# The summed log forget gates join the attention scores as two rounded rows

### What does this kernel compute?

```python
cum = jnp.cumsum(log_f, axis=-1)
...
s = jnp.einsum('bhtd,bhsd->bhts', qb, kb).astype(jnp.float32) * scale
s = s + cum[:, :, q0:end, None] - cum[:, :, None, :end]
s = jnp.where(kpos <= qpos, s, -jnp.inf)
p = jax.nn.softmax(s, axis=-1).astype(v.dtype)
```

### What does the change do?

The negated sums are split in two: nch is nct rounded to float32r, ncl is nct less nch, written as float32r. Two DMAs lay them out on two partitions of ncrow, and the matmul takes two rows of ones and two rows of sums, all of them float32r. Three VectorE operations come in behind nct. The semaphore counts that the transfer, and TensorE ahead of the first score, wait for go up to match.

```diff
--- before.py
+++ after.py
@@ -128,7 +128,7 @@
     oaT = at("oaT", [P, KT, 2, S], r1, F32R)
     x_in = at("x_in", [P, TT, D], r1)
     xT = at("xT", [P, KT, S], r1)
-    ncrow = at("ncrow", [1, FH, S], r1)
+    ncrow = at("ncrow", [2, FH, S], r1, F32R)
     xn = at("xn", [P, TT, D], r1 + 16384)
     rm = region(KT * S * 4)
     fq = at("fq", [P, 4, S], rm)
@@ -162,6 +162,8 @@
     ab = at("ab", [CH, S], gt + 7168)
     gl = at("gl", [RANK + 1, S], gt + 8192)
     nct = at("nct", [FH, S], gt + 7168)
+    nch = at("nch", [FH, S], gt + 5120, F32R)
+    ncl = at("ncl", [FH, S], gt + 6144, F32R)
     tri = at("tri", [P, P], gt + 9216)
     tri16 = at("tri16", [P, P], gt + 9728)
     fm = at("fm", [P, 3 * P], gt + 10240)
@@ -180,6 +182,7 @@
     rt = at("rt", [P, TT, NB], rb + 4096)
     ident = new("ident", [P, P])
     ones = new("ones", [P, P])
+    ones_r = at("ones_r", [2, P], gt + 4096, F32R)
     rmask = region(2 * P * 4)
     mhi = at("mhi", [P, P], rmask)
     mlo = at("mlo", [P, P], rmask + P * 4)
@@ -467,8 +470,9 @@
 
             norm_pow(0)
 
-            pool.wait_ge(s_fcd, 2)
-            nc.gpsimd.dma_start(ncrow[0:1, :, :], nct[:]).then_inc(s_rowcum, 16)
+            pool.wait_ge(s_fcd, 4)
+            nc.gpsimd.dma_start(ncrow[0:1, :, :], nch[:]).then_inc(s_rowcum, 16)
+            nc.gpsimd.dma_start(ncrow[1:2, :, :], ncl[:]).then_inc(s_rowcum, 16)
             for ag in range(8, 13):
                 fold(ag)
             for h in range(4):
@@ -1031,6 +1035,13 @@
                               ).then_inc(s_fcd, 1)
                 V.tensor_scalar(nct[:], ps[6][0:FH, 0:S], -1.0, None, ALU.mult).then_inc(s_fcd, 1)
 
+                dve.wait_ge(s_ones, 1)
+                V.tensor_copy(ones_r[:], ones[0:2, :])
+                dve.wait_ge(s_fcd, 2)
+                V.tensor_copy(nch[:], nct[:]).then_inc(s_fcd, 1)
+                dve.wait_ge(s_fcd, 3)
+                V.tensor_tensor(ncl[:], nct[:], nch[:].bitcast(F32), ALU.subtract).then_inc(s_fcd, 1)
+
             halves = (slice(0, P), slice(P, 3 * P))
 
             def fox_scores(n):
@@ -1478,14 +1489,15 @@
                     pe.wait_ge(s_bk[bank(("fq", n // 4), 0)], emptied(("fq", n // 4)))
                     pe.wait_ge(s_bk[bank(("fq", n // 4), 1)], emptied(("fq", n // 4)))
                 if n == 0:
-                    pe.wait_ge(s_rowcum, 16)
+                    pe.wait_ge(s_rowcum, 32)
+                    pe.wait_ge(s_fcd, 4)
                     pe.wait_ge(s_btd, 4)
                 else:
                     pe.wait_ge(s_S, n * 2)
                 for b, (c0, keys) in enumerate(((0, P), (P, S))):
                     T.matmul(ps[4][:, c0:c0 + keys], fq[:, j, b * P:b * P + P], fk[:, j, 0:keys],
                              start=True, stop=False)
-                    i = T.matmul(ps[4][:, c0:c0 + keys], ones[0:1, :], ncrow[0:1, n, 0:keys],
+                    i = T.matmul(ps[4][:, c0:c0 + keys], ones_r[:], ncrow[:, n, 0:keys],
                                  start=False, stop=True)
                 i.then_inc(s_qk, 1)
```

### What did one profiled run look like?

How to read it: one execution, slowest core, us unless ns; L and a number is a source line. 1 busy time by engine, 2 the same in 40 slices (tenths; PEclk the granted TensorE clock), 3 DMA queues, 4 the chain that set the end, 5 groups by cost and what they waited for, 6 DMA issues and landing times.

```text
span 1972.5 us, 21764 instructions
## 1 busy us (share of the span) xinstructions
PE 1898.7 (96%) x8483; PEld 1501.3 (76%) x8483; DVE 1184.9 (60%) x1442; ACT 840.3 (43%) x1050; POOL 32.5 (2%) x48
## 2 busy tenths in 40 slices
PE   7889999999998999999999998899999999999997
PEld 1167778788776877878888777788888888888885
DVE  5655556555665765655665667785555555555554
ACT  3145544535444544434434434444344444434443
POOL 1000000000000000000000000000000000000000
PEclk9989999999998999999999999899999999999999
DMA  9976786897888887788789778586666666666663
GB/s 356 387 229 166 177 227 211 188 209 199 234 203 191 245 195 217 237 232 243 249 235 225 232 259 266 174 286 215 194 190 188 188 194 187 183 196 190 188 183 127
DMA packets 232295, 428.89 MB, mean 217 GB/s; under 512 B 17833, under 2 KB 34265, under 8 KB 231554
## 3 DMA queue, kind: packets, MB, share of 16 engines
q1 hardware_dynamic: 231056, 421.89, 74.1%
q10 hardware_dynamic: 1106, 5.60, 0.7%
q0 software_dynamic: 32, 0.02, 0.0%
HBM read 425.34 MB, written 2.10 MB: 217 GB/s over the span
## 4 chain that ended last, share of the span: by engine, by line
PE 40%; issue 34%; DMA 15%; DVE 7%; ACT 4%; POOL 0%; SPq 0%; POOLq 0%; ACTq 0%; DVEq 0%
PE ps L1392 33%; DMA raw<-in_w_in 6%; ACT whi L540 3%; DVE wlo L952 3%; DMA first<-in_w_ada 2%; DMA raw<-in_w_ff 2%; DMA raw<-in_w_out 2%; DVE acc L972 2%; DMA raw<-in_w_ada 1%; PE ps L1347 1%; DMA raw<-in_w_proj_gla 1%; PE ps L1488 1%; PE ps L1486 1%; DMA raw<-in_w_proj_fox 1%; PE ps L1540 1%
## 5 line engine op out<-in xcount | busy, mean ns | idle before, releaser
L952 DVE TENSOR_TENSOR wlo<-raw,whi 128x1024 fp32r<-128x1024 f32 x608 | 749.2, 1234 | 713.0 <-ACT whi L540 710.5
L540 ACT ACTIVATE whi<-raw 128x1024 fp32r<-128x1024 f32 x608 | 643.5, 1060 | 1000.1 <-PE ps L1392 658.2
L1392 PE MATMUL ps<-whi,hT 128*128 128x512 f32 x2304 | 738.9, 396 | 6.2 <-DVE wlo L952 6.1
L1392 PEld LDWEIGHTS ps<-whi,hT 128*128 128x128 f32 x2304 | 436.8, 190 | 107.1 <-DVE wlo L952 10.3
L1392 PE MATMUL ps<-wlo,hT 128*128 128x512 f32 x1152 | 451.8, 392 | 0.0
L1392 PE MATMUL ps<-whi,obT 128*128 128x512 f32 x1280 | 403.8, 394 | 5.2 <-DVE wlo L952 3.5
L1392 PE MATMUL ps<-whi,oaT 128*128 128x512 f32 x1280 | 400.5, 391 | 0.0
L1392 PEld LDWEIGHTS ps<-whi,obT 128*128 128x128 f32 x1280 | 242.2, 189 | 57.5 <-DVE wlo L952 4.6
L1392 PEld LDWEIGHTS ps<-whi,oaT 128*128 128x128 f32 x1280 | 240.3, 188 | 51.5 <-issue 1.2
L1392 PEld LDWEIGHTS ps<-wlo,hT 128*128 128x128 f32 x1152 | 218.7, 190 | 44.9 <-issue 1.2
L1392 PE MATMUL ps<-wlo,obT 128*128 128x512 f32 x640 | 250.7, 392 | 0.0
(11 more groups left out here) (210 smaller groups left out, 821.8 us busy)
## 6 DMA issues: line engine op xcount, KB each, us to landing
raw<-in_w_ff SPq DMA_DIRECT2D x256, 512.0 KB, 4.1
raw<-in_w_in SPq DMA_DIRECT2D x224, 512.0 KB, 5.5
raw<-in_w_ada SPq DMA_DIRECT2D x160, 512.0 KB, 5.7
first<-in_w_ada SPq DMA_DIRECT2D x32, 512.0 KB, 9.7
raw<-in_w_in SPq DMA_DIRECT2D x64, 256.0 KB, 5.8
raw<-in_w_proj_fox SPq DMA_DIRECT2D x32, 512.0 KB, 4.6
raw<-in_w_proj_gla SPq DMA_DIRECT2D x32, 512.0 KB, 5.4
raw<-in_w_out SPq DMA_DIRECT2D x32, 512.0 KB, 5.4
```

What stands on the lines that cost most here:

```text
L540: nc.scalar.activation(whi[g % WRING][:], raw[POS_G[g] % RING][:], ACT.Copy).then_inc(s_hi, 1)
L952: V.tensor_tensor(wlo[g % WRING][:], raw[POS_G[g] % RING][:], whi[g % WRING][:].bitcast(F32), ALU.subtract).then_inc(s_lo, 1)
L1392: i = T.matmul(ps[bank(name, t)][:], src[:, kt, hl, tk], w[sl][:, k, :], start=(kt == 0 and n == 0), stop=(kt == KT - 1 and n == 2))
```

### How fast was the old version?

| What | Value |
| --- | --- |
| median of 3 (lowest to highest) | 1972.51 us (1969.59 to 1974.57) |
| profiled execution: its time, its span | 1974.57 us, 1972.5 us |
| granted TensorE clock, mean | 0.984 |
| TensorE busy | 1898.7 us (96%), 8483 instructions |
| TensorE weight loads | 1501.3 us (76%) |
| VectorE busy | 1184.9 us (60%) |
| ScalarE busy | 840.3 us (43%) |
| HBM | 425.34 MB read, 217 GB/s over the span |

### What was predicted before the run?

The prediction took TensorE to set the pace at the scores: 1972.5 us before, minus 12.5 us for 16 heads, plus 2 us lost to the weights' stream, gives 1962 us, range 1957 to 1968.

### Did it help?

Change in run time: -0.42%.

The changed kernel takes 1962.07 us (median of 20 executions, 1958.6 to 1970.0) beside 1970.47 us for the kernel before in as many (1964.79 to 1977.06): 8.4 us less, ratio 0.9958 with a 95% interval of 0.9946 to 0.997.

A forecast was written before the change was run, and what follows sets the result against it.

The forecast's parts named there:

- TensorE sets the pace where the scores are made, so its time reaches the end: Scores, 410 to 470 us: TensorE busy 59.84 of 60.00 us; every microsecond saved there can be gained at the end.
- The adding matmuls of a head fall from 1.04 to 0.26 us: Row matmuls at each head's scores: 0.41 and 0.63 us become 0.11 and 0.15 us, 0.78 us less a head.
- the forecast 12.5 us: Forecast TensorE saving at the scores: 0.78 us less a head over 16 heads.
- The price of 0.11 us for 256 columns: Row matmul's price from 16 pairs of 256- and 512-column matmuls: 0.34 us a pair, less 0.23 us for 512.
- The forecast's small allowance: Row matmuls: 0.15 us estimated for 256 keys and 0.11 for 128, as short matmuls hide their weight load less well.
- 2 us lost to the weights' stream: Last part of the heads, DMA engines at 0.93: faster TensorE needs its weights earlier, so 2 us taken off the gain.
- The forecast's other side: Score stretches: weights' stream paces, gain becomes DMA waits, one split 1.2 us later, about 1973.5 us; within 0.3% had 0.16.
- The VectorE operations and the second transfer cost nothing on the path: Three operations, about 1.2 us once, fall in VectorE's 3.68 us idle; second transfer issued some 25 us before first score.

### Why the forecast of 1962 us held, and which of its steps did not

**Main cause.** The kernel gained 8.4 us because the matmul that adds the gate sums to the scores needs one pass through TensorE's array instead of four: with everything else of the change kept and only that matmul back in full float32, it took 1971.84 us, ratio 1.0009 to the kernel before (0.9997 to 1.0021). The gain by the trace is 0.472 us a head (2.315 to 1.843 us of TensorE), 7.6 us for 16 heads, and the measured 8.4 us, 6 to 11 us by its interval, agree with it. Three VectorE operations, a second transfer and a second row of sums came in with the change and bring none of it.

**TensorE sets the pace where the scores are made, so its time reaches the end: right.** The time from the first head's scores to the last's fell by 6.7 us, where 15 heads had saved 7.1 us of TensorE. With the adding matmuls merged into one per head, 13.8 us less of TensorE brought 13.7 us (12 to 18 by the interval). In the stretch from 410 to 470 us TensorE stays busy for 60.00 of 60.00 us in the changed kernel, at a granted clock of 1.00.

**The adding matmuls of a head fall from 1.04 to 0.26 us: the step that missed.** They fell to 0.56 us (0.25 and 0.31), so the saving was 7.6 us and not the forecast 12.5 us. The price of 0.11 us for 256 columns was read off matmuls that read 128 partitions between others that do so too; there the weight load hides under the matmul before. The added row reads 2 partitions between matmuls of 128, and no load from it to the unit matmul behind the scores was hidden. The columns were priced well enough: 128 more of them take 0.06 us in rounded form and 0.22 us in full precision. What was left out is about 0.20 us besides the columns in each of the two matmuls, which the change doesn't touch. The forecast's small allowance for it was put down to short matmuls, and shortness is not the cause: with the rows padded to 128 partitions, the matmuls otherwise the same, a head's scores took 1.125 us instead of 1.843, and the kernel 1951.55 us. That is 0.18 us for each of the four changes between 2 and 128 partitions. With one adding matmul a head ahead of the scores, two changes instead of four, a head took 1.45 us, 0.16 to 0.20 us a change, and the kernel 1956.11 us. How the cost divides between going to 2 partitions and coming back isn't shown, as each run has as many of one as of the other; and why the load stays exposed at such a change is open.

The Trainium skill, in "FP8 and Floating Point Precision", section "TensorE Precision Notes", says that true float32 takes four passes of the array; the trace agrees, by 0.22 beside 0.06 us for 128 columns. In "TensorE: Matmul & The Clock Gate", section "The mechanism", it says in a list that a weight load overlaps running matmuls only where the two use different row groups; the paragraph ahead of the list also lets a load run ahead when it goes to the background weight buffer. Taken by itself the sentence of the list does not hold here, and the measurement decides: in the unit stream matmuls on all 128 partitions follow each other at 0.23 us with a load of 0.19 us apiece under them, and the loads came into the open where the rows in use changed. Which buffer a load went to, no run shows.

**2 us lost to the weights' stream: not seen in the times, one wait of 0.9 us in the trace.** The measured gain is no less than what TensorE saved, 8.4 beside 7.6 us. The profiled execution of the changed kernel has one wait of 0.9 us among the heads, and it leads back to a transfer of weights of 8.65 us. In the other traces TensorE stood idle between 200 and 470 us for 0.2 us before the change and 0.25 us with the full-precision matmul back, 0.0 us with the adding matmuls merged, 1.1 us with the rows padded and 1.9 us with the adding matmul left out, there also behind a transfer, of 9.62 us. The times can't confirm these losses: with the adding matmul left out 22.8 us of TensorE brought 19.8 us by the medians, but 18 to 24 us by the interval. The forecast's other side, that the gain turns into waits for the weights, did not come about (its 1973.5 us is a slip of 0.2 us: 1972.5 and a delay of 1.2 make 1973.7).

**The VectorE operations and the second transfer cost nothing on the path: right as far as it can be measured.** VectorE's idle time ahead of its next split fell from 3.68 to 2.71 us and was still ended by ScalarE. The three operations put 0.74 us ahead of VectorE's next work, where 1.2 us had been forecast. With full precision and all additions kept, the interval bounds their cost at 0.2%, some 4 us.

**The sum.** That the time came out at the forecast to 0.1 us is luck. Two errors partly cancelled, a saving forecast 4.9 us too large and a loss of 2 us that didn't come, which leaves a forecast gain of 10.5 us beside the measured 8.4. The forecast time met 1962.07 us also because it started from 1972.51 us, the median of 3 executions, where 20 give 1970.47 us.

### What carries over to other kernels?

Price a small matmul by a neighbour that reads as many partitions between matmuls like its own, and take the distance from start to start over the whole group, with the step of the matmul behind it. A matmul with two rows put between matmuls of 128 rows costs time beyond its columns, 0.33 to 0.39 us here for going in and coming out together, and that can exceed its columns: merge such matmuls (1956.11 us), or pad them with zeros (1951.55 us). Two matmuls of two rows one behind the other were not run. Look at what fills the zeros, too: beside GpSimd's 3.53 us of writing a VectorE cast of unchanged size took 3.42 us instead of 0.27. Where a stream of weights runs beside it, expect a part of a larger saving on TensorE to turn into waits: 1.1 us of 19.0 and 1.9 us of 22.8 in the traces here.

### What did the runs show of the hardware?

- Zero rows made a matmul cheaper: 126 partitions of zeros added to each of a head's two matmuls of two rows took 0.72 us off each head's 1.843 us, and 10.5 us off the kernel (1962.07 to 1951.55 us; the kernel before took 1970.47 and 1969.77 us beside them).
- A rounded matmul of 128 columns costs a single pass: it takes 0.06 us less than one of 256 columns (0.25 and 0.31 us), where in full precision the difference is 0.22 us.
- Weight loads of 1, 2 and 128 partitions are all recorded at 0.18 to 0.19 us for 128 columns; what differs in the traces is whether they start under the matmul before.
- While GpSimd filled 128 partitions of 4096 elements with zeros in 3.53 us, two VectorE casts beside it took 3.42 us each; without it they took 0.20 and 0.27 us (the first on fewer partitions).
